# Thirteen mixed expert groups with a spare place, no branch in the tail, and first refills in halves

**Profile.** The page is one execution under the profiler, slowest core; times in us unless marked ns, Lnnn a source line. Parts: engine busy times, 40 slices in busy tenths (PEclk is TensorE's granted clock), DMA queues, the critical chain, the costliest instruction groups (busy, mean ns, idle before and its releaser), DMA issues.

```text
span 756.3 us, 9687 instructions
## 1 busy us (share of the span) xinstructions
PE 711.6 (94%) x3441; PEld 364.3 (48%) x3441; DVE 317.7 (42%) x825; ACT 173.2 (23%) x423; POOL 68.7 (9%) x94
## 2 busy tenths in 40 slices
PE   6999999899999999969899999989999999999985
PEld 3476554445445544433447754454444444444442
DVE  2278653634523332312436865362444233322323
ACT  2014333112112211202301343310221122111211
POOL 1046121000000000000004621200000000000000
PEclk9999999999999999989999999997999999999999
DMA  9980673179999999998994057415899999999931
GB/s 332 435 369 1 253 305 133 52 271 402 399 413 429 421 427 425 424 424 337 424 430 173 0 201 314 171 57 222 346 382 419 427 421 428 424 427 424 421 161 58
DMA packets 22984, 237.89 MB, mean 315 GB/s; under 512 B 2577, under 2 KB 2961, under 8 KB 3857
## 3 DMA queue, kind: packets, MB, share of 16 engines
q1 hardware_dynamic: 22928, 237.17, 76.0%
HBM read 236.11 MB, written 1.05 MB: 314 GB/s over the span
## 4 chain that ended last, share of the span: by engine, by line
PE 89%; DVE 4%; DMA 3%; issue 2%; ACT 1%; SPq 1%; DVEq 0%; ACTq 0%
PE bank L711 25%; PE bank L739 13%; PE bank L684 8%; PE bank L491 8%; PE bank L590 7%; PE bank L751 6%; PE bank L503 5%; PE bank L517 4%; DMA ring<-experts 2%; DMA ring<-w_in 1%; PE bank L723 1%; PE bank L847 1%; PE bank L786 1%; PE bank L700 1%; PE bank L573 1%
## 5 line engine op out<-in xcount | busy, mean ns | idle before, releaser
L711 PE MATMUL bank<-ring,tokens 128*64 128x512 f32 (+2 forms) x672 | 188.1, 605 | 0.0
L1291 DVE TENSOR_SCALAR slot_home<-bank 128x256 fp32r<-128x256 f32 x28 | 11.9, 425 | 212.2 <-PE bank L725 212.2
L739 PE MATMUL bank<-ring,act_turned 128*64 128x512 f32 (+2 forms) x336 | 94.7, 597 | 1.4 <-ACT act_turned L1574 1.4
L711 PEld LDWEIGHTS bank<-ring,tokens 128*64 128x64 f32 (+2 forms) x672 | 59.0, 136 | 76.6 <-issue 76.5
L711 PE MATMUL bank<-slot,tokens 128*64 128x512 f32 (+1 forms) x192 | 85.3, 595 | 0.0
L1574 ACT COPY act_turned<-bank 128x256 f32<-128x256 f32 x28 | 10.4, 372 | 290.9 <-PE bank L725 290.9
L684 PE MATMUL bank<-selection,token_parts 128*128 128x256 f32 x448 | 69.5, 301 | 5.4 <-DVE selection L1193 3.6
L684 PEld LDWEIGHTS bank<-selection,token_parts 128*128 128x128 f32 x448 | 58.7, 196 | 25.6 <-issue 23.2
L711 PE MATMUL bank<-gate_up_slot,tokens 128*32 128x512 f32 (+1 forms) x160 | 70.6, 594 | 0.0
L590 PE MATMUL bank<-area,hT 128*128 128x512 f32 x128 | 59.8, 605 | 0.2
L491 PE MATMUL bank<-ring,hT 128*128 128x512 f32 x128 | 58.0, 613 | 0.9 <-DMA ring<-w_in 0.9
(11 more groups left out here) (298 smaller groups left out, 899.2 us busy)
## 6 DMA issues: line engine op xcount, KB each, us to landing
ring<-experts SPq DMA_DIRECT2D x43, 2048.0 KB, 15.5
ring<-experts SPq DMA_DIRECT2D x43, 1024.0 KB, 19.0
slot<-experts SPq DMA_DIRECT2D x12, 2048.0 KB, 14.1
gate_up_slot<-experts SPq DMA_DIRECT2D x10, 2048.0 KB, 15.8
ring<-w_in SPq DMA_DIRECT2D x16, 1152.0 KB, 12.8
slot<-experts SPq DMA_DIRECT2D x12, 1024.0 KB, 15.1
hT<-experts SPq DMA_DIRECT2D x10, 1024.0 KB, 14.3
area<-w_out SPq DMA_DIRECT2D x2, 4096.0 KB, 26.1
```

The source lines that it names most:

```text
L711: mm = pe.matmul(bank[0][i * p.w:i * p.w + p.w, :], xT[:, p.par, k, c:c + p.w], up_w[slot_of(j)][:, k * 2 * FF:(k + 1) * 2 * FF], start=False,
L739: mm = pe.matmul(bank[1 + h][c:c + p.w, :], ag[:, k, c:c + p.w], down_w[slot_of(j)][:, k * D + h * 512:k * D + h * 512 + 512], start=(k == ...
L1291: dve.tensor_scalar(home[:, :], bank[2][:, 0:SEQ], 0.0, None, ALU.is_gt).then_inc(home_ok.sem, 1)
```

**Old kernel.**

| | before |
|---|---|
| median of 3 runs | 760.32 us |
| the profiled execution's own time | 758.15 us |
| its span | 756.3 us |
| PE / DVE / ACT busy | 711.6 / 317.7 / 173.2 us |
| expert loads (gate-up) issued | 65, of 2048 KB |
| moved over the span | 237.89 MB, mean 315 GB/s |

**Task.**

```python
def _moe(h, router_w, router_b, w_gate_up, b_gate_up, w_down, b_down):
    ...
    top_val, top_idx = lax.top_k(logits, TOP_K)          # 4 of 32
    gates = jax.nn.softmax(top_val, axis=-1)
    ...
    gu = jnp.einsum('nrd,ndf->nrf', xb, w_gate_up[block_e]) + b_gate_up[block_e][:, None, :]
    gate = jnp.minimum(gu[..., :EXPERT_FF], SWIGLU_LIMIT)
    up = jnp.clip(gu[..., EXPERT_FF:], -SWIGLU_LIMIT, SWIGLU_LIMIT)
    act = (up + 1.0) * gate * jax.nn.sigmoid(SWIGLU_ALPHA * gate)
    y = jnp.einsum('nrf,nfd->nrd', act, w_down[block_e]) + b_down[block_e][:, None, :]
    ...
```

**Change tried.** There are 13 groups: nine of 64+64 slots, three of 32+32+32+32, and one of 64+32+32, whose last place is spare. No place has 128 slots. The vector engine computes which place overflows first; the spare place is given that expert, its ranks lowered by the width of its own place, and its excess is lowered by 32. The last groups are outside any branch, and all jobs, the first too, run in a loop behind the last group. The gate-up refills of the places 6 to 9 are issued in two halves, the first when half of the group's gate-up product is done. Group 1's product follows group 0's directly, and batch 1 is gathered behind it. The bias sums use four strips of 32 rows. The rows of w_in are loaded and used in the order 3 to 7, 0, 1, 2. The last sums are added to x in the order of column halves, and the output is stored in four parts.

```diff
-WIDTHS = (64, 64, 64, 64, 32, 64, 128, 64, 64, 64, 64, 32, 128, 32)
-GROUPS, BATCHES = len(WIDTHS), len(WIDTHS) // 2
+TWO, FOUR, MIXED = (64, 64), (32, 32, 32, 32), (64, 32, 32)
+LAYOUT = (TWO, TWO, TWO, FOUR, TWO, TWO, TWO, TWO, MIXED, TWO, FOUR, TWO, FOUR)
+GROUPS, BATCHES = len(LAYOUT), (len(LAYOUT) + 1) // 2
+N = E + 1
+SPARE = sum(len(w) for w in LAYOUT[:LAYOUT.index(MIXED) + 1]) - 1
+SPARE_W = 32
+W_IN_ROWS = (3, 4, 5, 6, 7, 0, 1, 2)
...
-JOB_SLOT = 1
+JOB_SLOT = 2
...
+def up_pieces(j):
+    return 2 if RING <= j < RING + 4 else 1
...
-        def for_jobs(eng, number, tail, body):
+        def for_jobs(eng, number, body):
             with eng.If(number > 0):
-                tail(True)
-            with eng.Else():
-                tail(False)
-            with eng.If(number > 1):
-                with eng.Fori(1, JOBS) as j:
+                with eng.Fori(0, JOBS) as j:
                     with eng.If(number > j):
                         body(j)
...
                 for g in range(GROUPS):
-                    free_up = [j for j in range(RING, E) if group_of[j - RING].n == g]
-                    free_down = [j for j in range(RING, E) if group_of[j - RING].n == g - 1]
+                    free_up = [j for j in range(RING, N) if group_of[j - RING].n == g]
+                    free_down = [j for j in range(RING, N) if group_of[j - RING].n == g - 1]
+                    in_parts = [j for j in free_up if up_pieces(j) == 2]
+                    if in_parts:
+                        sp_.wait_ge(*gu_half.at(l, g + 1))
+                    for j in in_parts:
+                        load_up_part(j, 0)
                     if free_up:
                         sp_.wait_ge(*gu_ps.at(l, g + 1))
...
-            sp_.dma_start(out, x[:, :, :]).then_inc(stored.sem, 16)
+            for h in range(2):
+                for t in range(TT):
+                    cols = slice(h * 512, h * 512 + 512)
+                    sp_.wait_ge(*x_ok.at(DEPTH, 2 * h + t - 3))
+                    sp_.dma_start(out[:, t, cols], x[:, t, cols]).then_inc(stored.sem, 16)
...
-                            pe.matmul(bank[4 + 2 * t + h][:, :], gT[0:E, t * P:t * P + P], bdn[0:E, h * 512:h * 512 + 512],
+                            strip = slice(E * (2 * t + h), E * (2 * t + h) + E)
+                            pe.matmul(bank[4 + 2 * t + h][:, :], gT[strip, t * P:t * P + P], bdn[strip, :],
                                       start=True, stop=False, skip_group_check=True)
...
+                def first_turns():
+                    gate_up(group[0])
+                    open_sums()
+                    gate_up(group[1])
+                    turn(group[0])
+                    pe.wait_ge(*sm_ok.at(l, 2))
+                    gather(1, 1, 0)
+                    down(group[0])
+                    gather(1, 1, 1)
+                    combine(group[0])
+                    gather(1, 1, 2)
+                    gather(1, 1, 3, b=1)
+
+                first_turns()
+                for n in range(2, GROUPS - 1):
                     group_turn(group[n], group[n - 1])
 
                 alone(pe, *list_ok.at(l, LIST_STEPS))
                 number, seen = entry(pe, 0, JOBS), entry(pe, 1, DEPTH * JOBS)
+                group_turn(group[GROUPS - 1], group[GROUPS - 2])
+                turn(group[GROUPS - 1])
+                down(group[GROUPS - 1])
+                combine(group[GROUPS - 1])
...
+                listed(dve.scalar_tensor_tensor(spared, place, 1.0, over, ALU.is_equal, ALU.mult))
+                listed(dve.tensor_tensor(of_spare[:, 0:4, :], by_place[:, 0:4, :], spared.unsqueeze(1).broadcast_to([P, 4, E]),
+                                         ALU.mult))
...
+                listed(dve.scalar_tensor_tensor(excess, spared, -float(SPARE_W), excess, ALU.mult, ALU.add))
```

More of the change, by code:

```diff
@@ L60, in at, with place_of @@
         return self.sem, layer * self.per + k + self.base
+def place_of(s):
+    return s if s < SPARE else E if s == SPARE else s - 1
 class Group:
     def __init__(self, n):
-        self.n, self.w = n, WIDTHS[n]
-        self.e0 = sum(P // w for w in WIDTHS[:n])
-        self.members = range(self.e0, self.e0 + P // self.w)
+        self.n, self.widths = n, LAYOUT[n]
+        s0 = sum(len(w) for w in LAYOUT[:n])
+        self.members = range(s0, s0 + len(self.widths))
+        self.tiles = [(s, sum(self.widths[:i]), self.widths[i]) for i, s in enumerate(self.members)]
+        self.alike, self.w, self.e0 = len(set(self.widths)) == 1, self.widths[0], place_of(s0)
         self.batch, self.first, self.off = n // 2, n % 2 == 0, n % 2 * P
@@ L75, with slot_of, load_of, last_group_in @@
 group_of = [gr for gr in group for _ in gr.members]
[L78 to L85, removed]
+width_of = {place_of(s): w for gr in group for s, _, w in gr.tiles}
+def slot_of(s):
+    return (s - 1) % RING
+def load_of(s):
+    return sum(slot_of(i) == slot_of(s) for i in range(s))
+def last_group_in(slot):
+    return max(group_of[s].n for s in range(N) if slot_of(s) == slot)
+def up_pieces(j):
+    return 2 if RING <= j < RING + 4 else 1
+def up_mark(j):
+    return 16 * sum(up_pieces(i) for i in range(j + 1) if slot_of(i) == slot_of(j))
 def sorted_place(j):
@@ L92, in sorted_place @@
         return j
-    places = sorted(range(FIXED, E), key=lambda i: (-group_of[i].w, i))
+    places = sorted(range(FIXED, E), key=lambda i: (-width_of[i], i))
     return FIXED + places.index(j)
@@ L138, in build @@
         units = sb("units", 4 * FF)
-        bdn = tokens[:, 2 * D:3 * D]
+        bdn = tokens[:, 2 * D:2 * D + D // 2]
         g, u, th, act_e = (units[:, FF * n:FF * n + FF] for n in range(4))
@@ L201, in build @@
         by_expert = gl[:, :, :].rearrange("p a (b e) -> p (a b) e", e=E)
-        gates, halfg, rank = (by_expert[:, TT * n:TT * n + TT, :] for n in range(3))
+        halfg, rank = (by_expert[:, TT * n:TT * n + TT, :] for n in (1, 2))
         sel = by_expert[:, 8, :].bitcast(BF16).rearrange("p (t e) -> p t e", t=TT)
@@ L215, in build @@
         key = sb("sort_keys", 2)
-        ids = sb("expert_ids", E, dt=I32)
+        ids = sb("expert_ids", N, dt=I32)
+        spare = sb("spare_place", 6)
         job_f = sb("job_f", 3 + 3 * JOBS)
@@ L245, in build @@
         wout_in = counter("w_out_landed", 16)
-        loads = [sum(slot_of(j) == n for j in range(E)) for n in range(RING)]
-        up_in = [counter(f"gate_up_slot{n}_landed", 16 * loads[n]) for n in range(RING)]
+        loads = [sum(slot_of(s) == n for s in range(N)) for n in range(RING)]
+        up_in = [counter(f"gate_up_slot{n}_landed", max(up_mark(j) for j in range(N) if slot_of(j) == n)) for n in range(RING)]
         down_in = [counter(f"down_slot{n}_landed", 16 * loads[n]) for n in range(RING)]
@@ L343, in _ @@
             for l in range(DEPTH):
-                def load_w_in(n):
-                    for k in ((0, 1), (2, 3, 4), (5, 6, 7))[n]:
-                        sp_.dma_start(win[:, k, :], one(w_in, l)[:, k * IN_W:k * IN_W + IN_W]).then_inc(win_in[k].sem, 16)
+                done = 0
                 if l:
-                    sp_.wait_ge(*dn_ps.at(l - 1, 2 * group_of[26].n + 2))
                     alone(sp_, *job_dn.at(seen + number, 0))
[L354 to L363, removed]
+                for i, k in enumerate(W_IN_ROWS):
+                    last = max(last_group_in(1 + c // SLOT) for c in (k * IN_W, k * IN_W + IN_W - 1)) + 1
+                    if l and last > done:
+                        done = last
+                        sp_.wait_ge(*dn_ps.at(l - 1, 2 * done))
+                    sp_.dma_start(win[:, k, :], one(w_in, l)[:, k * IN_W:k * IN_W + IN_W]).then_inc(win_in[k].sem, 16)
+                    if i == 1:
+                        if l:
+                            sp_.wait_ge(*gu_ps.at(l - 1, GROUPS))
+                        else:
+                            sp_.dma_start(cstb[:, :], consts_b).then_inc(once.sem, 16)
+                        sp_.dma_start(pa, one(small_a, l)).then_inc(pa_in.sem, 16)
                 sp_.wait_ge(*x_ok.at(l, 0))
@@ L371, in expert, with load_up_part @@
                 def expert(j):
-                    return j if j < FIXED else sp_.value_load(ids[0:1, j:j + 1], min_val=0, max_val=E - 1)
+                    if j == SPARE:
+                        alone(sp_, *list_ok.at(l, SPARE_STEPS))
+                    e = place_of(j)
+                    return e if e < FIXED else sp_.value_load(ids[0:1, e:e + 1], min_val=0, max_val=E - 1)
                 def load_up(j):
                     sp_.dma_start(up_w[slot_of(j)], one(experts, l * E + expert(j))[:, 0:GU]).then_inc(up_in[slot_of(j)].sem, 16)
+                def load_up_part(j, c):
+                    n = GU // 2
+                    sp_.dma_start(up_w[slot_of(j)][:, n * c:n * c + n], one(experts, l * E + expert(j))[:, n * c:n * c + n]
+                                  ).then_inc(up_in[slot_of(j)].sem, 16)
                 def load_down(j):
@@ L394, in _ @@
```

(138 more changed lines are left out.)

137 lines of the change are left out of this document (92 added, 45 removed).

**Forecast.** TensorE's gapless chain and DMA loads at 423 to 426 GB/s were taken as nearly level limits. From 760 us, 9 for layer one, 25 for layer two and 2 for the store came off: 724 us, range 716 to 765.

**Outcome.** Faster: a run takes 4.2% less time than it did.

The kernel after takes 728.4 us as the median of 4 runs (727.73 to 731.17), against 760.85 for the kernel before in the same runs: a ratio of 0.958, with a 95% interval of 0.955 to 0.961.

A forecast was written before the change was run, and what follows sets the result against it.

The forecast's parts named there:

- A group removed per layer: Expert stages: one group fewer per layer, worth 15.36 - 2.3 = 13 us of TensorE without its gathering.
- the walk of the ring: Expert weight loads at 425 GB/s: tenth and twelfth groups start about 4 and 11 us late, 15 us given back.
- the price of the mixed group: Expert stages: every group of 64 or 32 slots costs the same 15.36 us, however many experts it holds.
- The opening sums in strips: Opening sums (L786, 3.63 us) on four row strips side by side: an estimated 2.5 us off.
- The issue ahead of the tail: Layer one, ahead of the tail: 6.94 us of issue goes, counted as 7 us saved.
- Layer one saves 9, layer two 25, the store 2: Savings: layer one 9 us; layer two 9 + 16 with its overflow in the spare place; four-part store about 2.
- The way to the other side: Behind the tail: a second overflow becomes a job running alone, about 40 us, ending at 764 us; slower 0.25.
- Halved first refills fill only the start: Expert weight loads: the early halves of the refills only fill the start; no size given.

**Why the prediction was right, and where it was off.**

The main cause of the 32 us: the kernel before ran an overflow job in layer two and paid a branch ahead of its tail, and the kernel after has neither. The kernel before with its job list kept empty took 748.15 us, 11.7 less. With the branch taken out as well it took 739.58, another 8.6 less. The last 11.2 us, to 728.4, belong to everything else in the change. A group removed per layer, about 13 us of TensorE each, should have brought far more than that: against the kernel before without job and branch the expert stages shrank only from 218.2 and 220.0 us to 217.4 and 216.7, the end of the kernel by 2.3, and 2.9 lie in the parts ahead of the stages. The runs don't explain those 2.9: these parts differ by 1.6 and 2.5 us between two kernels whose code is the same there (the one before, and the one before without job and branch), so they can be scatter. The weight loads took the group's gain back: with a 33rd expert to load, the last group's weights landed 193 us after the end of group 0's gate-up in layer one, as they did with 32 experts in 14 groups.

- **The forecast of 724 us in a range of 716 to 765.** 728.4 us was measured. The direction and the main reasons held: job and branch go, and the loads eat up the group. Two steps were off, the walk of the ring and the price of the mixed group.

- **The walk of the ring of weight slots: the last group about 11 us late and an earlier one 4, 15 us given back.** This term was mis-sized. By the step of 15.36 us from group 4's gate-up at 199.08 us, group 12 would have started at 322.0 us. It started at 343.24, 21.3 us late, and took 8.92 us instead of 7.05: 23 given back in layer one. Of the 21.3, TensorE's slow mixed group accounts for 13.2 and a wait for the load for 7.5; but the load alone would have done the same. With the mixed group multiplied in equal strips, so that only loads delayed it, the last group was still 20.6 us late (344.23 us against 323.6), and the time stayed at 729.6 us. In after the last load came 151.8 us after group 3's gate-up (190.7 to 342.5), where a walk that ends 15 us late comes to 146; which of its loads it had too short isn't shown. Loads at 425 GB/s were the limit from 200 to 343 us. With 5.5 MB of them left out, and no arithmetic, the kernel took 719.3 us.

- **Every group of 64 or 32 slots costs the same.** This holds for groups of equal places only. The group of one 64 and two 32-slot places took 15.88 us in its gate-up and 7.94 in its down product, against 7.0 and 3.6, 13 us more per layer. The forecast missed it, and by luck the miss cost nothing here, since PE would have waited those 13 us for loads: equal strips turned them into waits (13.9 us of waits in all became 34.5, and the time stayed at 729.6).

- **The opening sums in strips, 2.5 us off, and 1.5 more from the opening.** The sums went from 3.63 to 1.07 us. Group 3's gate-up ended 41.1 us after group 0's, where before it was 46.4, so the opening gave 5.3 us in all, a little more than forecast.

- **The issue ahead of the tail, 7 us.** It is gone, as forecast, but a load took part of its place. In the kernel before without the job, removing 13.7 us of issue brought 8.6, because the last group then waited for its weights until 344.3 us.

- **Layer one saves 9, layer two 25, the store 2.** The stages gave 4.75 and 20.9 us, the end 2.4. Layer two's lead over layer one is the job, and it was sized rightly within the change, 16.2 us. Taken alone it is worth 11.7, because without a job the old kernel pays the branch in layer two as well.

- **The way to the other side: a job alone behind the tail costs about 40 us.** The price was right, and so was the danger named with it, an expert over 64 tokens that used to sit in a 128-slot group. With the spare place given to no one, the kernel took 807.5 us, 79 more, with a job of 39.6 us in each layer, although the old packing had none in layer one. By the reference's counts for its default inputs, that expert has 77 tokens in layer one. What the danger needed besides, a second overflow in the same layer, is absent: layer two's only one is an expert with 71 tokens in a fixed place of 64. So the spare place holds each. The forecast counted its gain for layer two alone. The spare place is therefore what the rest of the change stands on, though of its own it is no gain: it costs 3 MB of loads per layer, of which 2.75 MB are worth 4.5 us.

- **Halved first refills fill only the start.** This held. Loading them whole gave 729.6 us, the same within the spread.

**What to carry to other kernels.**

Where TensorE and the loads are both near full, cost a removed stretch of TensorE against the load queue: here 13 us of products per layer came out as 1 to 3 us, and 2.75 MB of loads per layer were worth 4.5 us. Take away a rare serial piece first: here the overflow pass gave 11.7 of about 15 us and the branch 8.6 of 13.7. When a place is added for overflow, count again what overflows, since the new packing can make cases that the old one had not: here a second job of 39.6 us, had there been no spare place.

**What the runs showed of the hardware.**

- Matmuls on column strips of different widths didn't overlap as those on equal strips do. In the mixed group the timeline of after alternates by step, the 64-column strip and then the two of 32 (start us, us, engine line op, tiles, shape, count):

```profile
260.74 1.07 PE L755 MATMUL bank<-slot,tokens 128*64 128x512 f32 x2
261.75 1.05 PE L755 MATMUL bank<-ring,tokens 128*32 128x512 f32 x4
262.73 1.07 PE L755 MATMUL bank<-slot,tokens 128*64 128x512 f32 x2
263.73 1.05 PE L755 MATMUL bank<-ring,tokens 128*32 128x512 f32 x4
```

  One step takes 1.99 us where a group of equal strips takes 0.88 (7.02 over 8), and with equal strips the same group took 7.05 us. The Trainium skill, "TensorEngine Tiling (Array Packing)", section Key Properties, says that a change of tiling mode, as opposed to a change of tile, drains the engine. The trace agrees: two changes of width per step make 1.99 us of what would be 0.88. If the two widths only ran one after the other, a step would take 1.76 us (twice 0.88, an estimate from these rows), so some 0.2 us more are lost. No other pair of widths was run.

- A branch on PE cost 6.7 to 7.0 us when it went to the code further on (13.7 us in two layers without a job), and 0.7 us when it went on into the next instructions (the kernel before: 7.6 us in all, of which 6.9 in layer one, so 0.7 in layer two, where its job ran). The Trainium skill, "Runtime: NRT & Kernel Launch", section Instruction fetch mechanics, says that a taken branch whose target lies outside the fetched window waits for a fetch of it. The rows agree in kind, with 7 us; they don't show the fetch itself.

- A product that followed a wait for a load ran slower. In after, a gate-up of 7.05 us took 8.92 us behind a wait of 7.5 us, and 9.64 behind the one of 6 us in layer two. The granted clock was 0.50 (1.2 GHz) for the first 4 us of the product in layer one, and 0.99 (2.4 GHz) in the next 4:

```profile
343.00:347.00 4.00, 4.00 (x21) 0.99 (x24) 0.00 (x0) 0.00 (x0) 0.00 (x0) 0.50 1.00 414
347.00:351.00 4.00, 4.00 (x40) 1.08 (x36) 0.00 (x0) 0.00 (x0) 0.00 (x0) 0.99 1.01 418
```

  A wait thus cost 1.9 and 2.6 us more than its length. The branch did the same: in the kernel before without the job, the product behind its 7.03 us took 8.44 us, with the clock at 0.51 from 334 to 338 us, where the same product takes 6.87 at full clock.

- A loop whose turns are empty isn't free: in the first layer of the kernel with the spare place unused, the 16 empty turns behind the job kept the vector engine from 392.2 to 401.0 us, 8.8 us.
